# Every second weight piece of a streamed encoder step issued from GpSimd's queue

## The edit

From piece 192 on (the first of gate 3 in feed-forward layer 2) every second piece, beginning with 193, is issued by GpSimd, after all that `pool_window` does; SyncE skips it. These 60 pieces keep their slots, their waits for the slot and their order. Their landings count on semaphores of their own, one for each slot that they use; no slot is used by both queues from piece 192 on.

```diff
 DEEP_FROM = FIRST["wo"] + DT
 X_FROM = FIRST["gate", 2, 0] + 20
+TWO_QUEUES_FROM = FIRST["gate", 2, 3]
+
+
+def from_pool(p):
+    return p >= TWO_QUEUES_FROM and (p - TWO_QUEUES_FROM) % 2 == 1
+
+
@@
+for _p in filter(from_pool, range(PIECES)):
+    LANDED[_p] = sum(from_pool(q) and RAW_SLOT[q] == RAW_SLOT[_p] for q in range(_p + 1))
+assert not {RAW_SLOT[_p] for _p in filter(from_pool, range(PIECES))} & {RAW_SLOT[_p] for _p in range(TWO_QUEUES_FROM, PIECES) if not from_pool(_p)}
@@
     landed = [sem(f"w_landed{k}") for k in range(RAW + SPARE + X_SPARE)]
+    pool_landed = {k: sem(f"w_pool_landed{k}") for k in sorted({RAW_SLOT[p] for p in filter(from_pool, range(PIECES))})}
@@
+    def landing(p):
+        return (pool_landed if from_pool(p) else landed)[RAW_SLOT[p]]
+
     def load(sp, p):
@@
-        sp.dma_start(raw(p)[:, cols_of(p)], a["w"][p - 2][:, cols_of(p)]).then_inc(landed[RAW_SLOT[p]], 16)
+        sp.dma_start(raw(p)[:, cols_of(p)], a["w"][p - 2][:, cols_of(p)]).then_inc(landing(p), 16)
 
     def piece_hi(act, p):
         if WHOLE[p]:
             return
-        act.wait_ge(landed[RAW_SLOT[p]], 16 * LANDED[p])
+        act.wait_ge(landing(p), 16 * LANDED[p])
@@
         for p in range(BEFORE_TABLES, PIECES):
+            if from_pool(p):
+                continue
             load(sp, p)
@@
         pool_ffn(pool, 1, "kv")
         pool_kv(pool)
         pool_window(pool)
+        for p in filter(from_pool, range(PIECES)):
+            load(pool, p)
```

## The computation

```python
def trunk(x, ...):
    for layer in range(2):
        x = x + 0.5 * swiglu(rms_norm(x), ffn1_w_gate, ffn1_w_up, ffn1_w_down)   # D 1024, F 2816
        h = rms_norm(x)
        y = mla_mixer(h, ...) if layer == 0 else sliding_window_attention(h @ swa_w_q, kv_k, kv_v) @ swa_w_o
        x = x + y
        x = x + 0.5 * swiglu(rms_norm(x), ffn2_w_gate, ffn2_w_up, ffn2_w_down)
        if layer == 0:
            kv_k, kv_v = rms_norm(x) @ w_kv_shared
    return rms_norm(x)
```

## Baseline

| | |
|---|---|
| time, median of 2 runs | 951.55 us (951.51 to 951.58) |
| profiled execution | 952.31 us, span 950.5 us on its slowest core |
| TensorE busy | 936.8 us, 99% |
| VectorE busy | 629.2 us, 66% |
| ScalarE busy | 501.3 us, 53% |
| GpSimd busy | 103.4 us, 11% |
| split of a piece into a spare slot, ScalarE (L448) | 1050 ns each, x84 |
| the same, VectorE (L460) | 1245 ns each, x84 |
| bytes by DMA | 171.77 MB; SyncE's queue q1 167.68 MB, GpSimd's q0 3.05 MB |

### One profiled run, no edit

How to read it: one execution, slowest core, us unless ns; L and a number is a source line. 1 busy time by engine, 2 the same in 40 slices (tenths; PEclk the granted TensorE clock), 3 DMA queues, 4 the chain that set the end, 5 groups by cost and what they waited for, 6 DMA issues and landing times.

```text
span 950.5 us, 16264 instructions; the slowest of 8 cores (946.3 to 950.5 us)
## 1 busy us (share of the span) xinstructions
PE 936.8 (99%) x6312; PEld 821.2 (86%) x6312; DVE 629.2 (66%) x983; ACT 501.3 (53%) x856; POOL 103.4 (11%) x122
## 2 busy tenths in 40 slices
PE   8999999999999999999999999999999999999997
PEld 7999999999999999989755999999996667556664
DVE  5644433333334456655387798888899988789896
ACT  6433332112222322244667686656669778788775
POOL 0000000000000025464000500020152000000000
PEclk9999999999999999999999999999999999999999
DMA  8625322223233222344400699676579999999992
GB/s 251 224 90 118 106 95 81 90 89 112 89 90 90 89 68 72 123 148 126 136 21 1 192 334 315 206 243 219 197 227 289 335 335 327 330 301 322 333 326 87
DMA packets 51275, 171.77 MB, mean 181 GB/s; under 512 B 6160, under 2 KB 8976, under 8 KB 51200
## 3 DMA queue, kind: packets, MB, share of 16 engines
q1 hardware_dynamic: 50160, 167.68, 55.3%
q0 software_dynamic: 1040, 3.05, 1.3%
HBM read 168.03 MB, written 1.63 MB: 178 GB/s over the span
## 4 chain that ended last, share of the span: by engine, by line
PE 92%; DVE 3%; issue 1%; ACT 1%; POOL 1%; DMA 1%; SPq 0%; ACTq 0%; DVEq 0%; POOLq 0%
PE ps L480 21%; PE ps L481 20%; PE ps L482 20%; PE ps L487 14%; PE ps L488 6%; PE ps L1353 1%; PE ps L1005 1%; PE ps L1367 1%; PE ps L1376 1%; DVE low L460 1%; DMA x<-in_x 1%; PE ps L1356 1%; PE ps L1902 0%; DVE low_spare L460 0%; PE ps L1213 0%
## 5 line engine op out<-in xcount | busy, mean ns | idle before, releaser
L460 DVE TENSOR_TENSOR low<-raw,wsplit 128x1024 fp32r<-128x1024 f32 (+1 forms) x212 | 260.9, 1256 | 23.7 <-ACT wsplit L448 23.4
L448 ACT ACTIVATE wsplit<-raw 128x1024 fp32r<-128x1024 f32 x213 | 215.2, 1042 | 75.7 <-PE ps L482 75.6
L480 PE MATMUL ps<-sp,wsplit 128*128 128x264 f32 x736 | 209.7, 285 | 3.4 <-DVE low L769 2.8
L481 PE MATMUL ps<-sp,low 128*128 128x264 f32 x736 | 208.5, 283 | 0.0
L482 PE MATMUL ps<-sp,wsplit 128*128 128x264 f32 x736 | 208.4, 283 | 0.0
L487 PE MATMUL ps<-sp,wsplit 128*128 128x416 f32 x472 | 144.4, 371 | 0.0
L480 PEld LDWEIGHTS ps<-sp,wsplit 128*128 128x128 f32 x736 | 138.6, 188 | 5.2 <-issue 2.2
L481 PEld LDWEIGHTS ps<-sp,low 128*128 128x128 f32 x736 | 138.7, 188 | 0.0
L482 PEld LDWEIGHTS ps<-sp,wsplit 128*128 128x128 f32 x736 | 138.0, 187 | 0.0
L460 DVE TENSOR_TENSOR low_spare<-raw_spare,wsplit 128x1024 fp32r<-128x1024 f32 x84 | 102.0, 1245 | 7.7 <-ACT wsplit L448 7.6
L480 PE MATMUL ps<-hid,wsplit 128*128 128x264 f32 x352 | 99.9, 284 | 0.0
(11 more groups left out here) (284 smaller groups left out, 1605.8 us busy)
## 6 DMA issues: line engine op xcount, KB each, us to landing
raw<-in_w SPq DMA_DIRECT2D x218, 512.0 KB, 6.3
raw_spare<-in_w SPq DMA_DIRECT2D x84, 512.0 KB, 11.5
raw_x<-in_w SPq DMA_DIRECT2D x4, 512.0 KB, 9.5
x<-in_x SPq DMA_DIRECT2D x3, 528.0 KB, 9.6
raw<-in_w_first SPq DMA_DIRECT2D x4, 256.0 KB, 7.5
l_park<-tab SPq DMA_DIRECT2D x1, 1024.0 KB, 12.6
kx<-krf POOLq DMA_DIRECT2D x2, 512.0 KB, 4.2
raw<-in_w SPq DMA_DIRECT2D x3, 256.0 KB, 2.8
```

Of the source, the lines that this page charges most:

```text
L448: nc.scalar.activation(hi, raw_, ACT.Copy).then_inc(w_hi, 1)
L460: nc.vector.tensor_tensor(lo, raw_, hi.bitcast(F32), ALU.subtract).then_inc(w_lo, 1)
L480: nc.tensor.matmul(out, w[0], xx[1], start=first, stop=False)
L481: nc.tensor.matmul(out, w[1], xx[0], start=False, stop=False)
```

## A guess before measuring

It took TensorE and the DMA engines to bind at once. A stall of 5 us at piece 193 and 3 us of small stalls, added to 951.5 us, gave 959.5 us; it predicted 960 us, between 952 and 975.

## On the chip

New time over old: 1.0089, so slower.

| | before | changed |
|---|---|---|
| time, median | 951.2 us | 959.98 us |
| ratio, 95% interval | | 1.0089 (1.0076 to 1.0102) |
| profiled execution | 952.31 us | 958.84 us |
| its slowest core, span | core 0, 950.5 us | core 1, 957.0 us |

Some executions of either kernel fall in a slower state, in which the cores of one die show a lower clock; all medians and ratios here leave them out (with its two slow ones the changed kernel's median is 960.15 us). The kernel became 0.9% slower, about 8.5 us.

The account below looks back on a forecast made before the run.

Parts of the forecast that it names:

- The first stall: At piece 193: issued at 752 us, ready at 762.5, wanted by TensorE at 757.5, so a 5 us stall.
- I add 3 us for small stalls until the window attention.: After the first stall, odd pieces have nearly no lead and landed data is out of order of need: 3 us more.
- A second queue adds no bytes per second to engines that are already busy all the time.: From piece 192 on, DMA engines stay busy throughout at 325 to 331 GB/s, so the second queue brings no bandwidth.
- The way to the other side: Splits' slack cuts the late start's cost to 1 us, two queues keep engines fuller: 949 us; within 2% had 0.82.
- The worse case: GpSimd's queue is served worse than SyncE's, every odd piece late through layer 3: 980 us; over 2% slower had 0.16.

## Afterwards

### Why the prediction was right in its time, and where its terms were off

The forecast was 960 us between 952 and 975, within 2%; measured were 960.0 us against 951.2, a ratio of 1.0089.

**The main cause** is seven loads that GpSimd issues too late. The odd pieces from 193 on stand in GpSimd's program behind a wait for piece 187. Seven of them (193 to 205) could have been loaded before it. With only these seven loads put ahead of the wait, and all 60 pieces still on GpSimd's queue, the kernel took 951.1 us, ratio 0.9991 (0.9978 to 1.0003): the whole cost was gone. The prediction named this wait and this piece, and the run bears it out.

**The first stall, forecast at 5 us.** The forecast was made of an issue 1.7 us after the wait, 8 us of landing, 2.3 us of splits, and a TensorE that gets that far 7.1 us after the wait. The trace of the slowest core has 1.70 us, 7.44 us, and 2.5 us up to 760.10 us, with TensorE's last matmul starting 6.7 us after the wait: 4.49 us idle. Each term is near there. But it is so on four cores only (4.0 to 4.5 us idle): on the other four the piece landed in 4.7 to 5.0 us, they stalled for 1.7 to 2.2 us, and from 770 to 820 us they lost 4.1 to 4.7 us, where 0.5 us is usual. From the end of the wait to the end of the kernel all eight are 7.5 to 8.9 us longer than before.

**"I add 3 us for small stalls until the window attention."** This was a margin and no sum, and its size was right in part by luck. On the slowest core the small stalls that it named gave 1.4 us, and 1.8 us came from the clock, which fell to 0.50 after the long stall; the forecast had no clock in it. On the cores with the short first stall the clock stayed at 1.00, and the small stalls gave more than 3 us. The Trainium skill, "TensorE: Matmul & The Clock Gate", section "Part 1: The HAM clock gate", says that an idle array drops to 1.2 GHz and activity lifts it again; by that rule the clock falls in the stall and comes back some time after, and the trace agrees: 0.43 us between the starts of matmuls behind the 4.49 us of idle time, and 0.23 again from 764.0 us on. The end of the small stalls was placed right: from 845 to 925 us TensorE is busy for 79.79 of 80 us, as before.

**"A second queue adds no bytes per second to engines that are already busy all the time."** True, but the step left something out. The engines did not stay busy: SyncE's even pieces came to the end of their slots, and the DMA share was 0.09 and 0.00 from 748 to 752 us. Before the change no window of 2 us in this stretch is under 299 GB/s. The lead of landed pieces is thus shorter in sum, and not only in another order.

**Why the same lateness costs 1 us elsewhere.** The same seven pieces, issued by SyncE as soon as piece 187 had been used, with its other loads in order behind them, cost 0.12% (0.02 to 0.23). It is not that GpSimd's queue is slow: with SyncE's queue held back, piece 193 landed in 3.6 to 5.9 us by GpSimd, and in 3.6 to 6.2 us when SyncE issued it and no other queue's loads ran beside it. Three differences are left. Writing the sinks' columns before the loads delays them by 1.7 us; without that delay the first stall was absent on some cores, but the kernel still took 957.1 us. GpSimd's late pieces share the engines with SyncE's next ones: beside them piece 193 took 4.7 to 5.0 us on four cores and 7.0 to 7.5 us on the others, and with SyncE held back 3.6 to 4.0 and 5.4 to 5.9 us, but that kernel still took 958.7 us, since SyncE's pieces were then the late ones. And the two queues that go on afterwards keep the shortage, each with its own half of the pieces: with one queue behind GpSimd's late loads TensorE of the slowest core lost 4.0 us at once and only the usual 0.5 us in the 50 us after 770 us (958.6 us in all); with two queues behind a lateness of SyncE's own it lost 0.6 us at once and 4.5 us later (956.6 us in all). These parts do not add to a clean sum; what each is worth in the changed kernel stays open. The Trainium skill, "DMA: Bandwidth & Descriptors", section "SWDGE vs HWDGE vs iDMA", says that the two kinds of queue feed different internal queues of each DMA engine, which takes turns between them. By that rule a late odd piece has to share each engine with SyncE's later ones, and the landings just given agree: on average 1.0 us longer beside them on the faster four cores, 1.7 us on the slower four. The turns themselves are not seen in any trace here.

**The way to the other side**, two queues that keep the engines fuller, 949 us, did not come: with no load late and both queues in use the ratio was 0.9991, and its windows from 748 to 845 us show 324 to 331 GB/s as before (326 to 330). **The worse case**, a GpSimd queue that makes every odd piece late through layer 3 at 980 us, did not come either: from 845 to 925 us GpSimd still issues every second piece, and TensorE loses nothing there that it did not lose before.

### What to carry to other kernels

An engine's instruction stream is a queue too: a load that is moved to it inherits every wait that stands ahead of it, so list those waits, and put the loads whose buffers are free first. Where the DMA engines and the compute engine are both near full, a shortage of landed data is paid wherever the margin is thinnest; a stall that a fix shortens may come back later, so measure the end and not the stall. Two queues that split one ordered stream let one half run ahead; use them only if none of the two can fall behind.

### What the runs showed of the hardware that was not expected

- After the DMA engines had run dry, the time from the issue to the first bytes differed by core. On core 1 of the changed kernel pieces 206 and 193 are issued at 750.08 and 750.17 us, and the share is 0.00 until 752.5 us; on core 5 they are issued at 747.71 and 747.80 us, and 147 GB/s flow from 748.5 to 749.0 us. In the run with SyncE's late loads (issued at 749.89 us) nothing flows from 750.5 to 751.5 us, so the long gap is not GpSimd's queue alone.
- The two cores of a pair (0 and 1, 2 and 3, 4 and 5, 6 and 7) did not fare alike: in the changed kernel the late piece took 4.7 to 5.0 us on one core of each pair and 7.0 to 7.5 us on the other. With the late loads on SyncE's queue it was 3.6 to 4.1 and 5.1 to 6.2 us. What the two cores of a pair share was not tested.
- The eight cores of the changed kernel shared their loss out differently. Idle time of TensorE from 748 to 770 us was 4.5 us on core 1 and 1.7 us on core 5, from 770 to 820 us 1.6 and 4.7 us. The sums are 6.1 and 6.5 us.
- GpSimd issued its 512 KB loads at 0.53 us each, in the changed kernel nine in one burst. With none of them late its 60 loads (31.5 MB) in the last quarter of the kernel cost nothing (951.1 us).
